# MoE entry of a decoder step: router on the unnormalized residual, the first expert's rows picked on the chip

## The chip, the cores and the metric

The kernel runs on one core of one Trainium2 chip. The metric is the device time of one execution in microseconds. Engines are named as the profile names them: PE is TensorE (PEld its weight loads), DVE is VectorE, ACT is ScalarE, POOL is GpSimd, SP is the sync engine, whose queue issues the weight transfers.

## What is computed

One inference step of a two-layer decoder, in float32, on 256 prompt tokens and 8 x 4 sample tokens: T = 288 token rows of width D = 1024. Layer 0 is a convolution module and a dense SwiGLU, layer 1 sparse attention and a top-2-of-8 mixture of experts (MoE), then a final RMSNorm. The change lies between attention and the first expert:

```python
h = h + out                                  # attention output projection, residual
xn = rmsnorm(h, p['norm_ffn'][i])
h = h + moe_ffn(xn, w_router, wg, wu, wd)

def moe_ffn(x, w_router, wg, wu, wd):
    logits = (xf @ w_router).astype(jnp.float32)
    top_v, top_i = lax.top_k(logits, TOP_K_EXPERTS)
    top_w = jax.nn.softmax(top_v, axis=-1)
    combine = jnp.sum(jax.nn.one_hot(top_i, N_EXPERTS) * top_w[..., None], axis=1)
    for e in range(N_EXPERTS):
        out = out + combine[:, e:e + 1] * swiglu(xf, wg[e], wu[e], wd[e])
```

`rmsnorm(x, g)` is x times 1 / sqrt(mean(x^2) + eps), a factor for each token, times the gain g, one for each channel. D_FF of an expert is 2816.

## The kernel before

The stream is held transposed: `hT` is 128 partitions x (8 channel chunks, 288 tokens). Tokens come in three tiles, `TILES`, of 128, 128 and 32. Each engine runs its own program in order, and semaphores (`wait_ge`, `then_inc`) tie them together; nothing is reordered. A float32 matmul call shows as two PE instructions in the profile, a transpose as one.

**Output projection.** Four weight slots of 256 columns (`START["wout"]`, loop `for j in range(4)`, line 1971) go through the helper `linear` (line 1549). After each chunk VectorE adds two channel chunks of the result from PSUM to `hT` (line 1374).

**Norm and router.** VectorE squares `hT` (line 1094), TensorE sums over channels with a matrix of ones (1518), ScalarE takes the root (723), VectorE the reciprocal (1086) and writes the normalized stream `xnT` (1089). TensorE multiplies it by the router weights `wr`, 24 calls of 8 columns (1983). VectorE ranks the eight logits of each token (1383 to 1394, `mk8` marks the chosen two), TensorE counts with a triangular matrix `before` how many earlier tokens chose each expert (1999, 2002: `pfx`, `count`), and VectorE turns the counts into row numbers of the gather buffer in HBM (1400 to 1432, `ridI`).

**Rows.** TensorE transposes `xnT` back to token rows (1989), ScalarE evicts them to `Xn` (971). GpSimd scatters them by `ridI` to `xg_scratch`, 128 rows for each expert, six indirect DMAs (702). ScalarE's queue loads expert 0's rows from there (`next_rows`, 989), TensorE transposes them (`rows_in`, 2018), ScalarE evicts to `XeT` (986). Beside it TensorE transposes the residual itself to rows (2012, ScalarE 981, `hN`) for the final sum.

**Experts.** Experts run one after the other, with at most `CAPS` rows each (96 for expert 0; 64 to 128 for the others). Those under 128 use `fewer`: eleven units `u` of gate and up matmuls (2099, 2118), each with SiLU on ScalarE (1024), a product on VectorE (1466, into `Hs`), and a turn of the columns (`columns_out`, 2074 and 2076; 1017); then the down projection (2133). While an expert runs, the rows of the next are loaded and turned. Weights come in slots of 1 MB; the SP queue has eleven (`mslots`), filled ahead for expert 0 as slots of the projection come free, then refilled in order, each when the unit that read it is done (`gu_mm`). A counter, `flag`, asks for further rounds when an expert has more rows than its cap.

## Time and profile before

| what | value |
|---|---|
| median of 3 runs | 1818.33 us (1815.42 to 1819.12) |
| profiled execution, its own time | 1818.53 us |
| its span in the trace | 1816.8 us |
| PE / PEld busy | 1649.1 us (91%) / 1210.1 us (67%) |
| DVE, ACT, POOL busy | 383.6, 264.3, 137.5 us |
| mean granted TensorE clock | 0.961 |
| HBM read, written | 450.52 MB, 40.98 MB |

The span is what the trace covers; the execution's own time has some 1.7 us around it. A row of the timeline gives the start in us from the span's start, the length, the engine, the line of the kernel, the operation and how many instructions are merged (x); in square brackets stands how long the engine had been idle before it and what ended that. "PEclk" in a table of windows is the granted share of TensorE's clock: 1.00 is 2.4 GHz, 0.50 is 1.2 GHz. "DMA" is the mean busy share of the 16 DMA engines.

### The profile page before, as it was taken

What the parts mean: (1) busy time and instruction counts of PE and PEld (TensorE: products, weight loads), DVE (VectorE), ACT (ScalarE), POOL (GpSimd) and SP (SyncE); (2) the same over time, 40 slices, a digit from 0 to 9 for tenths busy, and PEclk for the clock granted to TensorE, in tenths of its full rate; (3) what the DMA queues carried; (4) which work ended last, traced back from release to release, by engine and by line L of the source; (5) the groups of instructions that cost most, each with busy time, mean ns of one, the idle gap of its engine ahead of it and who ended that gap; (6) DMA issues with size and microseconds to landing.
All of it is one profiled execution on the core that took longest, in us unless ns stands there. A gap on an engine that the chain in (4) does not pass through costs nothing.

```text
span 1816.8 us, 43051 instructions
## 1 busy us (share of the span) xinstructions
PE 1649.1 (91%) x19124; PEld 1210.1 (67%) x19124; DVE 383.6 (21%) x842; ACT 264.3 (15%) x606; POOL 137.5 (8%) x198
## 2 busy tenths in 40 slices
PE   7869999799999899999888699879997999999982
PEld 5668998577777688666557455469554569845541
DVE  2999002200000200556532110000000000000002
ACT  2001002100000011454530210100010100001011
POOL 0272000030000000203300100000000000000001
PEclk9989999899999999899998799999998999999997
DMA  7965555595457361659966399998999998989995
GB/s 226 239 173 162 188 188 209 154 382 182 132 219 269 125 132 63 263 186 296 332 153 243 143 357 395 390 391 319 356 342 402 382 398 318 338 307 361 395 390 197
DMA packets 274188, 485.94 MB, mean 267 GB/s; under 512 B 32880, under 2 KB 149498, under 8 KB 273368
## 3 DMA queue, kind: packets, MB, share of 16 engines
q1 hardware_dynamic: 244096, 396.72, 63.2%
q0 software_dynamic: 13120, 45.15, 7.1%
q10 hardware_dynamic: 16792, 41.35, 6.6%
q8 instruction: 152, 2.49, 0.6%
q14 instruction: 28, 0.23, 0.0%
HBM read 450.52 MB, written 40.98 MB: 271 GB/s over the span
## 4 chain that ended last, share of the span: by engine, by line
PE 47%; issue 44%; DMA 3%; ACT 3%; DVE 2%; ACTq 1%; another core or an unknown queue 1%; POOL 0%; POOLq 0%; DVEq 0%
PE ps L1549 15%; PE ps L1605 9%; PE ps L1699 5%; PE ps L1721 2%; DMA arena<-in_conv_w_pw 2%; PE ps L1886 2%; PE ps L1744 2%; PE ps L1805 1%; PE ps L1897 1%; PE ps L1953 1%; PE ps L1518 1%; PE ps L1801 1%; ACT arena L951 1%; PE ps L1836 1%
## 5 line engine op out<-in xcount | busy, mean ns | idle before, releaser
L1549 PE MATMUL ps<-arena 128*128 128x288 f32 x1216 | 303.0, 413 | 6.4 <-DMA arena<-in_conv_w_pw 4.6
L1549 PEld LDWEIGHTS ps<-arena 128*128 128x128 f32 x1216 | 234.8, 194 | 73.3 <-DMA arena<-in_conv_w_pw 5.1
L2099 PE MATMUL ps<-arena 128*32 128x256 f32 x4224 | 247.9, 387 | 20.5 <-DMA arena<-in_moe_w_up 19.4
L2099 PEld LDWEIGHTS ps<-arena 128*32 128x32 f32 x4224 | 136.0, 111 | 113.3 <-issue 30.2
L1605 PE MATMUL ps<-arena 64*64 64x128 f32 x4096 | 159.5, 312 | 19.0 <-DMA arena<-in_cmp_w 13.0
L1605 PEld LDWEIGHTS ps<-arena 64*64 64x64 f32 x4096 | 155.4, 248 | 22.9 <-DMA arena<-in_cmp_w 13.4
L2046 PE MATMUL ps<-arena 128*128 128x128 f32 x1408 | 159.3, 276 | 6.5 <-DMA arena<-in_moe_w_gate 6.5
L2046 PEld LDWEIGHTS ps<-arena 128*128 128x128 f32 x1408 | 159.0, 193 | 7.4 <-issue 7.4
L2133 PE MATMUL ps<-arena 128*32 128x256 f32 x2640 | 149.3, 380 | 13.5 <-DMA arena<-in_moe_w_down 13.5
L1466 DVE TENSOR_TENSOR arena<-arena,ps 64x256 f32<-64x256 f32 (+2 forms) x66 | 32.5, 492 | 499.5 <-ACT arena L1024 499.5
L2133 PEld LDWEIGHTS ps<-arena 128*32 128x32 f32 x2640 | 82.7, 109 | 75.7 <-DMA arena<-in_moe_w_down 20.0
L1132 DVE SCALAR_TENSOR_TENSOR arena<-arena 128x256 f32<-128x256 f32 x240 | 119.7, 588 | 0.0
L1699 PE MATMUL ps<-arena 128*128 128x288 f32 x352 | 85.8, 405 | 1.5 <-DVE arena L1172 1.5
L510 POOL DMA_DIRECT2D arena<-in_cache_kv x64 | 45.2, 712 | 469.9 <-PE ps L1777 352.6
L1699 PEld LDWEIGHTS ps<-arena 128*128 128x128 f32 x352 | 66.4, 189 | 20.9 <-DVE arena L1172 2.0
L2056 PE MATMUL ps<-arena 128*128 128x512 f32 x176 | 76.1, 592 | 0.2
L708 POOL DMA_INDIRECT arena<-yg_scratch,arena x6 | 5.5, 921 | 782.1 <-ACTq L1053 780.6
L2056 PEld LDWEIGHTS ps<-arena 128*128 128x128 f32 x176 | 33.2, 189 | 41.9 <-issue 41.9
L2118 PE MATMUL ps<-arena 128*32 128x256 f32 x960 | 54.9, 380 | 0.0
L1456 DVE TENSOR_TENSOR arena<-arena,ps 128x256 f32<-128x256 f32 x22 | 9.3, 421 | 212.9 <-ACT arena L1002 212.9
L1017 ACT ACTIVATE arena<-ps 128x128 f32<-128x128 f32 (+2 forms) x66 | 20.1, 304 | 230.6 <-PE ps L2076 230.6
L947 ACT ACTIVATE arena<-ps 128x1024 f32<-128x1024 f32 x40 | 38.8, 1023 | 50.7 <-PE ps L1886 50.7
(347 smaller groups left out, 1347.1 us busy)
## 6 DMA issues: line engine op xcount, KB each, us to landing
arena<-in_moe_w_gate SPq DMA_DIRECT2D x88, 1024.0 KB, 13.6
arena<-in_moe_w_up SPq DMA_DIRECT2D x88, 1024.0 KB, 12.3
arena<-in_moe_w_down SPq DMA_DIRECT2D x88, 1024.0 KB, 12.1
arena<-in_cache_kv SPq DMA_DIRECT2D x176, 256.0 KB, 5.5
arena<-in_cache_kv POOLq DMA_DIRECT2D x80, 256.0 KB, 7.3
xg_scratch<-arena POOLq DMA_DIRECT2D x26, 512.0 KB, 18.4
arena<-in_conv_w_pw SPq DMA_DIRECT2D x12, 1024.0 KB, 12.0
arena<-in_ffn_w_gate SPq DMA_DIRECT2D x11, 1024.0 KB, 12.1
```

The costliest lines, as they stand in the source:

```text
L510: eng.dma_start(dst, src).then_inc(sem(key_sem(pr, u)), 16)
L947: sc.activation(view(key_slot(g // 10, g % 10), 2, 512), ps[:, bk:bk + 2, :], ACT.Copy)\
L1132: ins = v.scalar_tensor_tensor(out=o, in0=f, scalar=tap, in1=o, op0=ALU.mult, op1=ALU.add)
L1549: ins = mm(dst, w[:, k, c * P:(c + 1) * P], rhs[:, k, :], start=(k == 0), stop=(k == KD - 1))
L1605: ins = mm(ps[64 * kvi:64 * kvi + 64, 2 * (b % 2) + r, 0:P], x[rows, kvi, :, d], w1d[rows, kvi, d, :], start=(d == 0), stop=(d == HD - 1), ...
L1699: ins = mm(ps[:, c, 0:T], w[:, kk, c * P:(c + 1) * P], Hf[:, 2 * k + kk, :], start=(k == 0 and kk == 0), stop=(k == 10 and kk == 1))
L1721: mm(ps[0:n, bk + t, 0:KVC], xnT[:, k, t0:t0 + n], w[:, k, :], start=(k == 0), stop=(k == KD - 1))
L2046: ins = mm(dst, w[k][:, c * P:(c + 1) * P], XeT[:, k, :], start=(k == 0), stop=(k == KD - 1))
L2056: ins = mm(ps[:, 4 + c, :], He[:, 2 * k + kk, :], w[:, kk, 512 * c:512 * (c + 1)], start=(k == 0 and kk == 0), stop=(k == 10 and kk == 1))
L2099: ins = mm(ps[quarter(j), bk, 0:2 * P], XeT[:, k, quarter(g)], pair[m][k], start=(k == 0), stop=(k == KD - 1), skip_group_check=True)
L2118: ins = mm(ps[quarter(j), bk, 2 * P:4 * P], XeT[:, k, quarter(2)], (held, pair)[r][m][k], start=(k == 0), stop=(k == KD - 1), skip_group_c ...
L2133: ins = mm(ps[quarter(j), 4 + g, 0:256], rows(g, k, kk), w[:, kk, 256 * j:256 * (j + 1)], start=(k == 0 and kk == 0), stop=(k == 10 and kk ...
```

## The change

The normalization as a stage of its own is gone. The gain of the norm is multiplied into the router weights once, early in the kernel; the router then runs on `hT`, half of it before the last chunk of the projection, the other half after. The order of the logits of one token does not depend on the token's factor, so ranking runs on the raw logits, and the factor `rcol` enters only in the softmax (`scale`) and where rows are used.

`hT` itself is transposed to rows, once (`rows_turned`, half before the last chunk, half after); ScalarE copies each piece to `hN` and squares it with a running sum (`halfsq`), from which `rcol` comes. Expert 0's rows are not read from HBM: VectorE compares each token's place in expert 0's list (`at0`) with 0 to 95 and multiplies by `rcol`, which gives a matrix `chosen` of 96 columns; TensorE multiplies the rows `hN` by it, 24 calls, which puts expert 0's tokens, transposed and scaled, into PSUM; VectorE evicts them times the gain to `XeT`. The rows for the other experts, `Xn`, are made afterwards by VectorE and scattered as before; expert 1's are loaded from within expert 0's units. The gain of the norm comes in as a row (`gainF`), with the final norm's.

```diff
-            gp.wait_ge(sem("wout_done"), 1)
+            gp.wait_ge(sem("o_mm"), PAIRS)
+            for dst, gain in ((gainF, a["norm_ffn"][1]), (gam, a["norm_final"])):
...
-            norm(3)
-            for t, (t0, n) in enumerate(TILES):
-                act.wait_ge(sem("xr_mm"), t + 1)
...
+            sc.activation(small[:, 7:8], ident[:, 0:1], ACT.Sqrt)
+            for half in range(2):
+                for t, (t0, n) in enumerate(TILES):
+                    act.wait_ge(sem("hn_mm"), 3 * half + t + 1)
+                    rows, cols = ps[0:n, (1, 4)[half] + t, :], slice(512 * half, 512 * half + 512)
+                    sc.activation(hN[0:n, t, cols], rows, ACT.Copy).then_inc(sem("hn_ev"), 1)
+                    sc.activation(Xn[0:n, t, cols], rows, ACT.Square, accum_out=halfsq[0:n, t, half:half + 1])\
+                      .then_inc(sem("hn_sq"), 1)
+            act.wait_ge(sem("norm_sq"), KD + 5)
+            sc.activation(rcol, ssq, ACT.Sqrt, scale=1.0 / D, bias=eps).then_inc(sem("norm_root"), 1)
...
+            sc.activation(small[:, 7:8], ident[:, 0:1], ACT.Silu)
...
-            act.wait_ge(sem("xg_out"), 6 * 16)
-            next_rows(0)
-            rows_in(1)
-            next_rows(1)
...
+                    if n == 0 and u == 5:
+                        act.wait_ge(sem("xg_out"), 6 * 16)
+                        next_rows(1)
...
+            v.tensor_tensor(wr, wr, vec[:, FFN1:FFN1 + KD].unsqueeze(2).to_broadcast([P, KD, NE]), ALU.mult)
...
-            ins.then_inc(sem("wout_done"), 1)
-            dve.wait_ge(sem("wout_done"), 1)
-            norm(3, sqM)
+            v.memset(Hs[0:64], 0.0)
...
+            link(v.scalar_tensor_tensor(out=at0, in0=pfx[:, :, 0], scalar=1.0, in1=mk8[:, :, 0], op0=ALU.add, op1=ALU.mult))
+            link(v.tensor_scalar(at0, at0, -1.0, None, ALU.add))
+            dve.wait_ge(sem("hn_sq"), 6)
+            v.tensor_tensor(ssq, halfsq[:, :, 0], halfsq[:, :, 1], ALU.add).then_inc(sem("norm_sq"), 1)
+            dve.wait_ge(sem("norm_root"), 4)
+            link(v.reciprocal(rcol, rcol))
+            for t, n in tiles:
+                ins = v.tensor_scalar(chosen[0:n, t, :], ps[0:n, 7, 0:C0], at0[0:n, t:t + 1], rcol[0:n, t:t + 1],
+                                      ALU.is_equal, ALU.mult)
+            ins.then_inc(sem("norm_out"), 1)
...
+            dve.wait_ge(sem("xt_mm"), 1)
+            turned = ps[:, 4:6, :].rearrange("p a (b c) -> p (a b) c", c=P)
+            v.tensor_tensor(XeT[:, :, 0:C0], turned[:, :, 0:C0],
+                            vec[:, FFN1:FFN1 + KD].unsqueeze(2).to_broadcast([P, KD, C0]), ALU.mult).then_inc(sem("xe_ev"), 1)
+            dve.wait_ge(sem("gam_in"), 32)
+            for t, n in tiles:
+                v.scalar_tensor_tensor(out=Xn[0:n, t, :], in0=hN[0:n, t, :], scalar=rcol[0:n, t:t + 1], in1=gainF[0:n, :],
+                                       op0=ALU.mult, op1=ALU.mult).then_inc(sem("xr_ev"), 1)
...
             for j in range(4):
+                if j == 3:
+                    route(0, 4)
+                    rows_turned(0)
...
+            route(4, KD).then_inc(sem("rt_mm"), 1)
             rows_turned(1)
+            mm(ps[:, 7, 0:P], ones, before, start=True, stop=True)
...
+            pe.wait_ge(sem("hn_ev"), 6)
+            pe.wait_ge(sem("norm_out"), NO + 5)
+            for c in range(KD):
+                for t, (t0, n) in enumerate(TILES):
+                    ins = mm(ps[:, 4 + c // 4, (c % 4) * P:(c % 4) * P + C0], hN[0:n, t, c * P:(c + 1) * P], chosen[0:n, t, :],
+                             start=(t == 0), stop=(t == 2))
...
-            pe.wait_ge(sem("hn_ev"), 3)
-            rows_in(1)
```

The lines of the changed kernel are 19 to 20 further on for PE and 15 to 20 for DVE. How its instructions stand is shown at three places. A row is line, operation, output and input, shape, and in brackets the semaphores that it waits for; `arena` is all of SBUF, `ps` PSUM.

TensorE at the end of the projection before; line 1549 is the projection's last chunk, 1518 the sums of squares, 1983 the router:

```order
L1549 MATMUL ps<-arena 128x288 [waits ring_full4]
L1549 MATMUL ps<-arena 128x288 x15
L1518 MATMUL ps<-arena 128x288 [waits norm_sq,wout_done]
L1518 MATMUL ps<-arena 128x288 x3
L1518 MATMUL ps<-arena 128x288 [waits norm_sq]
L1518 MATMUL ps<-arena 128x288 x3
L1983 MATMUL ps<-arena 128x8 [waits norm_out] x8
```

And now; 1996 is the router, 2004 the transposes of `hT`, 1568 the last chunk:

```order
L1996 MATMUL ps<-arena 32x8
L2004 MATMUL ps<-arena 128x128 x8
L2004 MATMUL ps<-arena 32x128 x4
L1568 MATMUL ps<-arena 128x288 [waits ring_full4]
L1568 MATMUL ps<-arena 128x288 x15
L1996 MATMUL ps<-arena 128x8 [waits norm_out]
```

Half of the router and half of the transposes moved ahead of the last chunk, and the sums of squares left TensorE.

TensorE ahead of the first expert before; 2012 are the last transposes of `hT`, 2018 those of expert 0's rows, 2099 the expert:

```order
L2012 MATMUL ps<-arena 32x128 [waits hn_ev]
L2012 MATMUL ps<-arena 32x128 x7
L2018 MATMUL ps<-arena 128x128 [waits xe_in,hn_ev]
L2018 MATMUL ps<-arena 128x128 x7
L2099 MATMUL ps<-arena 32x256 [waits ring_full0,ring_full1,gu_ev,xe_ev]
```

And now; 2024 and 2027 are the prefix counts, 2033 the pick, 2119 the expert:

```order
L2024 MATMUL ps<-arena 32x8 x3
L2027 MATMUL ps<-arena 128x8 x3
L2033 MATMUL ps<-arena 128x96 [waits norm_out,hn_ev]
L2033 MATMUL ps<-arena 128x96 x23
L2119 MATMUL ps<-arena 32x256 [waits ring_full0,ring_full1,gu_ev,xe_ev]
```

The wait for a load (`xe_in`) went; in its place stands one for VectorE's `chosen` (`norm_out`) and ScalarE's rows (`hn_ev`).

VectorE after the row numbers before; 1432 writes `ridI`, 1434 to 1438 order the experts:

```order
L1432 CAST arena<-arena 128x6 [waits dve_chain]
L1434 TENSOR_TENSOR arena<-arena 1x64
L1436 TENSOR_TENSOR arena<-arena 1x64 [waits dve_chain]
L1437 TENSOR_REDUCE arena<-arena 1x8 [waits dve_chain]
L1438 TENSOR_SCALAR arena<-arena 1x8 [waits dve_chain]
```

And now; 1446 writes `ridI`, 1449 evicts the picked rows, 1453 makes `Xn`:

```order
L1446 CAST arena<-arena 128x6 [waits dve_chain]
L1449 TENSOR_TENSOR arena<-ps,arena 128x8x96 [waits xt_mm]
L1453 SCALAR_TENSOR_TENSOR arena<-arena 128x1024 [waits gam_in]
L1453 SCALAR_TENSOR_TENSOR arena<-arena 128x1024
L1453 SCALAR_TENSOR_TENSOR arena<-arena 32x1024
L1456 TENSOR_TENSOR arena<-arena 1x64
```

The eviction and the three products came in ahead of the rest of the chain, which ends in the flag and is followed by the first expert's products.

## Rows read from the trace of the kernel before

**Rows 1.** Timeline: start us, us, engine, line, operation, [idle before <-releaser].

```profile
976.09 0.75 DVE L1374 TENSOR_TENSOR arena<-arena,ps 128x576 f32<-128x576 f32 x1 [7.00 <-PE ps L1549]
...
986.99 7.97 PE L1983 MATMUL ps<-arena 128*128 128x8 f32 x48 [4.47 <-DVE arena L1089]
...
994.88 3.52 PE L1989 MATMUL ps<-arena 128*128 128x128 f32 x16
...
995.06 0.17 DVE L1383 COPY arena<-ps 128x16 f32<-128x16 f32 x1 [5.09 <-PE ps L1983]
...
997.40 0.18 DVE L1394 TENSOR_SCALAR arena<-arena 128x24 f32<-128x24 f32 x1
...
998.24 1.11 PE L1999 MATMUL ps<-arena 128*128 128x8 f32 x12
...
1000.31 0.17 DVE L1400 COPY arena<-ps 128x16 f32<-128x16 f32 x1 [2.57 <-PE ps L2002]
...
1004.59 0.17 DVE L1432 CAST arena<-arena 128x6 int32<-128x6 f32 x1
...
1006.68 1.04 POOL L702 DMA_INDIRECT xg_scratch<-arena  x1 [29.00 <-issue]
...
1007.51 0.91 DVE L1459 MEMSET arena<- 64x1024 f32 x1 [0.15 <-issue]
...
1013.05 0.85 POOL L702 DMA_INDIRECT xg_scratch<-arena  x1 [0.30 <-issue]
...
1019.29 1.94 PE L2018 MATMUL ps<-arena 128*128 128x128 f32 x8 [11.62 <-DMA arena<-xg_scratch]
...
1022.34 8.61 PE L2099 MATMUL ps<-arena 128*32 128x256 f32 x128 [1.11 <-ACT arena L986]
...
1028.05 0.42 DVE L1466 TENSOR_TENSOR arena<-arena,ps 64x256 f32<-64x256 f32 x1 [19.63 <-ACT arena L1024]
...
1034.82 3.64 PE L2099 MATMUL ps<-arena 128*32 128x256 f32 x64
...
1035.06 0.37 SPq L607 DMA_DIRECT2D arena<-in_moe_w_up  x1
...
1087.66 1.09 PE L2018 MATMUL ps<-arena 128*128 128x128 f32 x8
```

**Rows 2.** Windows: us, busy (count) of PE, PEld, DVE, ACT, POOL, clock, DMA.

```profile
982.60:986.90 4.30, 0.00 (x0) 0.00 (x0) 2.44 (x3) 1.78 (x2) 0.00 (x0) 1.00 1.00 367
...
988.00:990.00 2.00, 2.00 (x10) 2.00 (x11) 1.97 (x6) 0.00 (x0) 0.00 (x0) 0.50 1.04 387
...
997.00:998.40 1.40, 1.40 (x11) 1.40 (x9) 0.63 (x5) 0.92 (x1) 0.00 (x0) 0.60 0.86 317
...
1002.20:1005.00 2.80, 2.71 (x13) 2.71 (x14) 2.39 (x15) 2.71 (x6) 0.00 (x0) 0.50 0.00 0
...
1024.00:1026.00 2.00, 2.00 (x28) 1.01 (x24) 0.00 (x0) 0.00 (x0) 0.00 (x0) 0.64 0.01 4
```

**Rows 3.** Windows of 20 us in the expert stage, columns as in rows 2.

```profile
1114.00:1134.00 20.00, 20.00 (x350) 11.55 (x346) 1.28 (x3) 2.89 (x8) 0.00 (x0) 1.00 1.05 390
...
1194.00:1214.00 20.00, 12.91 (x116) 12.14 (x117) 0.42 (x1) 0.98 (x2) 0.00 (x0) 0.83 1.05 392
```

**Rows 4.** Costliest groups by line and form: busy us, mean ns, idle before.

```profile
L2046 PE MATMUL ps<-arena 128*128 128x128 f32 x1408 | 159.3, 276 | 6.5 <-DMA arena<-in_moe_w_gate 6.5
...
L1983 PE MATMUL ps<-arena 128*128 128x8 f32 x32 | 6.9, 350 | 4.6 <-DVE arena L1089 4.5
...
L1493 DVE SCALAR_TENSOR_TENSOR arena<-arena 128x1024 f32<-128x1024 f32 x2 | 2.6, 1286 | 0.1
...
L960 ACT ACTIVATE arena<-ps 128x512 f32<-128x512 f32 x20 | 10.0, 590 | 0.0
```

**Rows 5.** Line 1132 on VectorE, 50 to 60 and 100 to 120 us: ns min/median/max.

```profile
L1132 DVE SCALAR_TENSOR_TENSOR arena<-arena x23: 478/481/488, 49.9 to 58.6; 128x256 f32<-128x256 f32 x23
...
L1132 DVE SCALAR_TENSOR_TENSOR arena<-arena x24: 832/872/958, 99.8 to 119.4; 128x256 f32<-128x256 f32 x24
```

More of the change, by code:

```diff
@@ L341, in build @@
         ssq = take(3)
+        halfsq = take(3, 2)
+        rcol = take(3)
+        at0 = take(3)
         rkA = take(3, NE, NE)
@@ L344, in build @@
         HT = He.rearrange("p a b -> p (a b)")
+        C0 = CAPS[0]
+        chosen = HT[:, 0:3 * C0].rearrange("p (t c) -> p t c", t=3)
+        gainF = XeN
+        NO = 3 * KD
         key8 = take(NE)
@@ L692, in _ @@
                     kv_unit(gp, page, pr, u)
-            gp.wait_ge(sem("wout_done"), 1)
-            gain = a["norm_final"]
-            gp.dma_start(gam, bass.AP(tensor=gain.tensor, offset=gain.offset, ap=[[0, P], [1, D]])).then_inc(sem("gam_in"), 16)
+            gp.wait_ge(sem("o_mm"), PAIRS)
+            for dst, gain in ((gainF, a["norm_ffn"][1]), (gam, a["norm_final"])):
+                gp.dma_start(dst, bass.AP(tensor=gain.tensor, offset=gain.offset, ap=[[0, P], [1, D]])).then_inc(sem("gam_in"), 16)
             gp.wait_ge(sem("xg_zero"), 26 * 16)
@@ L1049, in _ @@
                 act.wait_ge(sem("y_put"), YPUT[NE] + 2 * NE * 48)
-                act.wait_ge(sem("xe_in"), (3 * NE + 2) * 16)
+                act.wait_ge(sem("xe_in"), (3 * NE + 1) * 16)
             act.wait_ge(sem("y_put"), YPUT[NE])
-            act.wait_ge(sem("xe_in"), (NE + 2) * 16)
+            act.wait_ge(sem("xe_in"), (NE + 1) * 16)
             act.sem_inc(sem("y_all"), 1)
@@ L1373, in _ @@
                 dve.wait_ge(slot_used, START["wout"] + j + 1)
-                ins = v.tensor_tensor(hT[:, 2 * j:2 * j + 2, :], hT[:, 2 * j:2 * j + 2, :], ps[:, 2 * j:2 * j + 2, 0:T],
-                                      ALU.add)
-            ins.then_inc(sem("wout_done"), 1)
-            dve.wait_ge(sem("wout_done"), 1)
-            norm(3, sqM)
+                if j == 1:
+                    v.memset(halfsq, 0.0)
+                v.tensor_tensor(hT[:, 2 * j:2 * j + 2, :], hT[:, 2 * j:2 * j + 2, :], ps[:, 2 * j:2 * j + 2, 0:T],
+                                ALU.add).then_inc(sem("norm_out"), 1)
+            v.memset(Hs[0:64], 0.0)
             link(v.memset(lg, 0.0))
@@ L1445, in _ @@
             link(v.tensor_reduce(wgt, pick, AXX, ALU.add))
-            link(v.tensor_tensor(key8, ps[:, 5, 24:32], cap8, ALU.subtract))
+            link(v.tensor_tensor(key8, ps[:, 0, 24:32], cap8, ALU.subtract))
             link(v.tensor_reduce(flagf, key8, AXX, ALU.max))
@@ L1458, in experts @@
                      .then_inc(sem("gu_ev"), 1)
-            link(v.memset(Hs[0:64], 0.0))
             def fewer(n, turn, ng):
@@ L1970, in _, with route, rows_turned @@
             pe.wait_ge(sem("ot_ev"), PAIRS)
+            def route(k0, k1):
+                for k in range(k0, k1):
+                    if k % 2 == 0:
+                        pe.wait_ge(sem("norm_out"), NO + k // 2 + 1)
+                    for t, (t0, n) in enumerate(TILES):
+                        ins = mm(ps[0:n, 0, 8 * t:8 * t + 8], hT[:, k, t0:t0 + n], wr[:, k, :], start=(k == 0 and t == 0),
+                                 stop=(k == KD - 1), skip_group_check=True)
+                return ins
+            def rows_turned(half):
+                for t, (t0, n) in enumerate(TILES):
+                    for c in range(4):
+                        ins = tr(ps[0:n, (1, 4)[half] + t, c * P:(c + 1) * P], hT[:, 4 * half + c, t0:t0 + n], ident)
+                    ins.then_inc(sem("hn_mm"), 1)
             for j in range(4):
+                if j == 3:
+                    route(0, 4)
+                    rows_turned(0)
                 w = slot(START["wout"] + j).rearrange("p (k n) -> p k n", k=KD)
@@ L1976, in _ @@
                 ins.then_inc(slot_used, 1 if j < 3 else 1 + M0 - NPRE)
-            pe.wait_ge(sem("wout_done"), 1)
-            norm(3, sqM)
-            for t, (t0, n) in enumerate(TILES):
-                for k in range(KD):
-                    operand(k)
-                    ins = mm(ps[0:n, 4, 8 * t:8 * t + 8], xnT[:, k, t0:t0 + n], wr[:, k, :], start=(k == 0),
-                             stop=(k == KD - 1))
-            ins.then_inc(sem("rt_mm"), 1)
-            def rows_turned(t):
-                t0, n = TILES[t]
-                for c in range(KD):
-                    ins = tr(ps[0:n, 2 * (t % 2) + c // 4, (c % 4) * P:(c % 4 + 1) * P], xnT[:, c, t0:t0 + n], ident)
-                ins.then_inc(sem("xr_mm"), 1)
-            rows_turned(0)
+            route(4, KD).then_inc(sem("rt_mm"), 1)
             rows_turned(1)
+            mm(ps[:, 7, 0:P], ones, before, start=True, stop=True)
             pe.wait_ge(sem("mk_ready"), 1)
```

42 lines of the change are left out of this document (13 added, 29 removed).

## The prediction, made before the changed kernel ran

> **What bounds the kernel now.** I read the chain of waits first, then the timeline of the stretch that the diff touches, then table after table of windows. The page's chain is nearly all TensorE work and issue, so the end is set by TensorE and by the weights it streams. In 20 us windows the expert stage is of two kinds: TensorE full at a DMA share above 1 (1114 to 1134), or TensorE waiting (12.9 of 20 us busy at 1194 to 1214) while the DMAs run at 392 GB/s [rows 3]. So that stage moves as a block: it ends earlier only if it starts earlier, and its start is the first expert's first matmul.
>
> The timeline shows that start held up. The last chunk of the output projection is added to the residual at 976.09, and the first expert matmul runs at 1022.34 [rows 1]: **46.25 us** with no expert matmul in them. The weight stream stands still too: the eleven slots are filled, and the next transfer is issued at 1035.06, when the first two units are done [rows 1]. Inside the 46 us the reader is to see a row of hand-overs: normalization until 986.99, router matmuls, ranking, prefix counts, row numbers at 1004.59, then the scatter's six issues (1006.68 to 1013.9), the load back and eight transposes at 1019.29, and the eviction [rows 1].
>
> **The change part by part.** S is the end of the projection's last chunk; each term is what passes on the path.
>
> *Inserted ahead of S.* Half the router (12 calls, 24 instructions) and 12 transposes now stand before the last chunk. At the full clock 12 eight-column instructions took 1.11 us (at 998.24), 0.092 each, and 8 transposes 1.09 us (at 1087.66), 0.136 each [rows 1]: 24 x 0.092 + 12 x 0.136 = **3.8 us**. At the lower clock it would be 7.97 / 48 = 0.166 and 1.94 / 8 = 0.24 [rows 1], 6.9 us. I take the full clock, since TensorE has just run three chunks of the projection without a gap. ScalarE's six PSUM passes for this half lie beside the chunk.
>
> *Projection to router sums.* Gone are squares, their sums, root, reciprocal and scaling: 976.84 to 986.99, 10.1 us, and half of the router's 7.97 [rows 1]. Left are the other 24 router instructions, 2.2 us, with VectorE's add (0.75) and the moved memset (0.91) [rows 1] beneath them: **2.3 us** with the hand-over, 4.1 at the low clock.
>
> *Ranking* is unchanged: 995.06 to 997.58 [rows 1], **2.6 us**. The other 12 transposes and one matmul (2 us) lie under it. *Prefix counts*: 998.24 to 1000.31 [rows 1], **2.1 us**.
>
> *New on VectorE.* After the two copies (0.3) come two small operations (0.4), one sum (0.2), ScalarE's root of three columns, a reciprocal (0.2) and three one-hot products of 128x96 out of PSUM. Such small operations take 0.17 to 0.18 [rows 1]; a product lies between 0.17 (128x16) and 0.75 (128x576) [rows 1], by length 0.27. The root is under the 0.59 of a 128x512 pass [rows 4]; I take 0.4 with hand-overs. Sum **2.4 us**. The squares must be there: three tiles, a copy and a square of 128x512 each, at 0.59 to 0.9 a pass (ends of an estimate: the copy of [rows 4], and half as much again for the sum), give 3.6 to 4.5 us after the first turned tile at S + 2.9, so S + 6.5 to 7.4, against S + 7.7 when VectorE asks. Hidden, by 0.3 us at worst.
>
> *The pick.* 24 calls, 48 instructions, 128-wide weights, 96 columns. At the full clock the nearest is the 128-column form, 159.3 / 1408 = 0.113 [rows 4]; at the low clock the 8-column form, 6.9 / 32 = 0.215 [rows 4]. Ends: 5.4 and 10.3 us. Which clock? The granted clock was 0.50 from 988 to 990, after TensorE had stood idle from 982.6 to 986.9; it rose to 1.00 at the end of the transposes that began at 994.88 (0.60 over 997.0 to 998.4), and again some 3 us after the first expert had begun (0.64 over 1024 to 1026); the transposes from 1002.2 to 1005 stayed at 0.50 [rows 2]. After S TensorE has idle gaps and short work for nine us, so I expect the pick to start low and to rise on the way: 18 instructions at 0.215 and 30 at 0.113, with 0.3 for the end, **7.6 us**.
>
> *Eviction.* 128x768 by VectorE: 0.75 x 768 / 576 = **1.0 us** [rows 1], 1.1 with hand-overs. VectorE reaches it in time: the row-number chain (1000.31 to 1004.76 without the copies, 4.2 us [rows 1]) runs under the pick, even at 5.4.
>
> *Gone:* the scatter, the load, eight transposes and an eviction ahead of the first expert (1004.76 to 1022.34, 17.6 us [rows 1]); also the 24 rows-of-residual transposes.
>
> Path from the old S: 3.8 + 2.3 + 2.6 + 2.1 + 2.4 + 7.6 + 1.1 = **21.9 us instead of 46.25: 24.3 gained**. Then three corrections. The first 128 expert instructions took 8.61 us at a clock that rose on the way, where 64 take 3.64 at the full one [rows 1]; after the pick I expect it risen: **1.3 gained**. The load of expert 1's rows (0.5 MB) was made while the stream stood still and now falls in it: 0.52 MB / 390 GB/s [rows 3] = **1.4 lost** (0 if a unit's wait covers it). The router weights' scaling, one small VectorE operation ahead of a norm for which TensorE waits: **0.2 lost**.
>
> Edits costed at nothing, and their cover. The last seven prefetched slots are asked for 3.8 us later, behind the chunk; the first four of them are needed only at the third unit, 30 us after that issue. The gain vectors' loads, moved ahead of the projection, are awaited only after the eviction. The scatter and its three products stay off the path: VectorE does the products (3 x 1.29 [rows 4]), the rest of the row chain (1004.76 to 1007.36, 2.6 [rows 1]) and the first unit's 0.42 [rows 1], done 6.9 us after the first expert matmul; TensorE asks at 7.3. That cover is 0.4 us thick. ScalarE's wait for the scatter stands behind six units, some 35 us after the first expert matmul; the scatter needs 1.3 + 7.2 + a few us.
>
> Sum: -24.3 - 1.3 + 1.4 + 0.2 = **-24.0**. The profiled execution took 1818.53 us (span 1816.82), 0.2 above the median of the runs, so no correction: **1794.5 us**.
>
> **The rivals.** *Low clock throughout.* The pick all at 0.215 (+2.7), the second router half and the prefix at the low prices (+1.8 and about 1), the first expert unrisen (+1.3); or the inserted piece cools TensorE and costs the chunk behind it 2 to 3 us. For it: a low clock held from 1002.2 to 1005 under steady transposes [rows 2]. Against: two rises some 3 us after work resumed. About 1798 to 1804, middle **1801**.
>
> *VectorE and GpSimd in each other's way.* The three products, with two SBUF inputs, now run beside the scatter's issues. The same 128x256 operation took 481 ns beside GpSimd's DMA issues (50 to 60 us) but 872 beside its tensor operations (99.8 to 119.4) [rows 5]. By the second price the products last 3.1 us longer, the 0.4 us cover is gone, TensorE stands 2.7 us at its first turn of columns; and a scatter pushed 3 us later falls half into the weight stream (288 rows x 2 x 4 KB = 2.36 MB, 3 us at 390 GB/s). **1797 to 1800.5.** The Trainium skill, "SBUF — State Buffer", section "SBUF: two separate sides", holds that the two engines share a port pair as an exclusive lock, taken by a VectorE operation with two SBUF inputs only against a GpSimd operation that reads SBUF. The 872 agrees; that the issues left 481 untouched speaks for the forecast, but those were plain DMA issues, and these are indirect ones, for which no row stands.
>
> *Slower than before: ScalarE blocked on the scatter.* The wait for the scatter now sits inside the first expert's units. If each of the six scatter DMAs, one after the other, waits for the stream's batch of four 1 MB slots (10.8 us at 390 GB/s), the last lands 68 us after the first expert matmul; the units stand from 35 on, 33 lost: **1827**. It decides against the kernel from 9.4 us each on. Against it: the issues are over some 2 us before the stream resumes.
>
> *No effect*: the first expert waits for something else, as weights: **1818**. Against: the chain above names each releaser.
>
> **How the numbers follow.** Forecast 0.62, low clock 0.19, VectorE and GpSimd 0.12, slower 0.04, no effect 0.03. The low end takes the pick at 5.4 and the load covered: 1790.9, say 1790. The high end takes in most of the low-clock case: 1802. That leaves out the last two and a part of each side, under 0.2. Faster by over 0.2% (3.6 us, about what a measurement can tell here from no change): 0.93; within: 0.03; slower: 0.04.
>
> **What would show it.** In the profile of the changed kernel: the last projection chunk ends near 980 instead of 976; the pick's 48 instructions begin some 9.4 us later and take 5.4 to 10; the first expert matmul runs near 998; the first weight issue after the filled slots comes near 1009.5; and the stretch from there to the end is as long as before within 2 us. The forecast is wrong if the pick starts later than 992 (ScalarE's squares late), if TensorE stands for VectorE in the first unit, or if the later stretch grows by what the start gained.

## The result and the profile after

The changed kernel takes **1803.27 us** in the median (1800.54 to 1808.29) against 1817.92 beside it (1815.42 to 1819.12): ratio 0.9923, 95% interval 0.9904 to 0.9941. It is faster, by about 0.8%, well clear of 0.2%. Forecast were 1794.5, with a range of 1790 to 1802: the direction is right, some 9 us of the gain are missing, and the time lies 1.3 us above the range. The profiled execution took 1803.56, its span is 1801.9.

The timeline of the stretch (start us, us, engine, line, operation, [idle before <-releaser]) answers to [rows 1]. Lines: 1996 router, 2004 transposes of the residual, 1568 projection, 2024 prefix counts, 2033 the pick, 2119 the first expert, 1449 the eviction, 1453 the products for the scatter, 709 the scatter, 2094 the first turn of columns.

```profile
965.79 2.81 PE L1996 MATMUL ps<-arena 128*128 128x8 f32 x24
968.53 2.82 PE L2004 MATMUL ps<-arena 128*128 128x128 f32 x12
971.14 8.24 PE L1568 MATMUL ps<-arena 128*128 128x288 f32 x32
979.42 0.76 DVE L1379 TENSOR_TENSOR arena<-arena,ps 128x576 f32<-128x576 f32 x1 [12.68 <-PE ps L1568]
982.09 0.18 DVE L1386 COPY arena<-ps 128x16 f32<-128x16 f32 x1 [0.82 <-PE ps L1996]
984.91 1.36 PE L2024 MATMUL ps<-arena 128*128 128x8 f32 x12
987.23 0.17 DVE L1403 COPY arena<-ps 128x16 f32<-128x16 f32 x1 [2.46 <-PE ps L2027]
989.72 14.17 PE L2033 MATMUL ps<-arena 128*128 128x96 f32 x48 [2.60 <-DVE arena L1413]
1003.93 0.96 DVE L1449 TENSOR_TENSOR arena<-ps,arena 128x768 f32<-128x768 f32 x1 [10.21 <-PE ps L2033]
1004.80 3.66 DVE L1453 SCALAR_TENSOR_TENSOR arena<-arena 128x1024 f32<-128x1024 f32 x3
1004.94 9.25 PE L2119 MATMUL ps<-arena 128*32 128x256 f32 x128 [1.05 <-DVE arena L1449]
1007.01 1.17 POOL L709 DMA_INDIRECT xg_scratch<-arena  x1 [66.92 <-DVE arena L1453]
1014.12 0.33 PE L2094 MATMUL ps<-arena 128*128 128x128 f32 x1
```

The row to see is the pick: 14.17 us, nearly half of the whole stretch. Windows of TensorE (stretch, length, busy and count, granted clock, DMA share, GB/s) tell the clock; they answer to [rows 2]:

```profile
968.60:971.40 2.80, 2.80 (x13) 0.50 0.68 266
972.00:979.00 7.00, 7.00 (x31) 1.00 0.00 0
989.80:996.80 7.00, 7.00 (x25) 0.50 1.05 385
996.80:1003.80 7.00, 7.00 (x25) 0.50 0.49 180
1005.00:1009.00 4.00, 4.00 (x40) 0.50 0.07 27
1010.00:1014.00 4.00, 4.00 (x80) 1.00 0.90 351
```

The pick ran at 0.50 (1.2 GHz) from its first to its last instruction, and so did the first half of the first expert behind it. In the same timeline TensorE's weight loads (PEld) of the pick show a pattern that repeats for each of the eight channel chunks; the row below them, from the listing of that line, sums its idle time in us and the times:

```profile
994.99 0.93 PEld L2033 LDWEIGHTS ps<-arena 128*128 128x128 f32 x4 [0.17 <-issue]
996.08 0.50 PEld L2033 LDWEIGHTS ps<-arena 32*128 32x128 f32 x2 [0.17 <-issue]
```

```profile
  issue: 5.2, 16
```

Four loads on 128 rows, 0.17 us of nothing, two loads on 32 rows, 0.17 us of nothing. The 5.2 us are one wait of 2.66 ahead of the pick and fifteen of these gaps, 2.5 us.

**What belongs to the change.** In this execution the output projection began at 940.71, in the one before at 943.06. All that differs ahead of it is the small scaling of the router's weights and the issue of the two gain loads just before it, and over the thirteen profiles of the changed kernel and its variants that start lies anywhere between 939.6 and 948.0. I therefore count from the projection's first matmul, for terms too small for the spread of the runs. From there the first expert matmul comes after 79.28 us before and **64.23** after (-15.05); its first 128 instructions take 8.61 and 9.25 (+0.64); the rest to the span's end 785.85 and 787.71 (+1.86). Sum: **-12.55 us** made by the change in this pair of executions; 2.35 of what the pair differs by lie ahead of it.

### The profile page after: what moved, and what is told of

The parts are those of the page before. It is cut to its first block, busy times and chain, and to the rows that moved or that the text cites. A ratio compares the mean times of both kernels' runs of the same rounds, so it can differ in the third digit from the quotient of the medians.

```text
span 1801.9 us, 43068 instructions
## 1 busy us (share of the span) xinstructions
PE 1653.5 (92%) x19126; PEld 1213.0 (67%) x19126; DVE 381.2 (21%) x845; ACT 264.4 (15%) x619; POOL 138.1 (8%) x199
## 3 DMA queue, kind: packets, MB, share of 16 engines
q8 instruction: 152, 2.49, 0.6%
## 4 chain that ended last, share of the span: by engine, by line
PE 47%; issue 43%; DMA 3%; ACT 3%; DVE 2%; ACTq 1%; another core or an unknown queue 1%; POOL 0%; SPq 0%; POOLq 0%; DVEq 0%
PE ps L1568 15%; PE ps L1624 9%; PE ps L1718 5%; PE ps L1740 2%; DMA arena<-in_conv_w_pw 2%; PE ps L1763 2%; PE ps L1905 2%; PE ps L1824 1%; PE ps L1972 1%; PE ps L1916 1%; PE ps L1820 1%; PE ps L2033 1%; ACT arena L958 1%; DMA arena<-in_cache_kv 1%
```

## The experiments

The theory after the first look: the pick lost the gain, for two reasons that hang together, the change between calls on 128 and on 32 rows, and the clock. The rivals: the clock alone, lowered by the idle 2.6 us ahead; the pick's short instructions as such; its columns; three calls in a row that add into one place. The other terms that came out high (the inserted piece, the first expert, the later stretch) have runs of their own.

All profiles in one table, us, read as above. Inserted: the add behind the last chunk, less the 33.03 us after the projection's start where it stood before the change.

| kernel | inserted | pick | first expert after the projection's start | its first 128 | rest | start to end |
|---|---|---|---|---|---|---|
| before | 0 | | 79.28 | 8.61 | 785.85 | 873.74 |
| the change | 5.68 | 14.17 | 64.23 | 9.25 | 787.71 | 861.19 |
| the change, once more (e10) | 4.06 | 14.17 | 62.21 | 8.40 | 786.61 | 857.22 |
| e1, order | 5.75 | 8.30 | 59.40 | 8.50 | 786.66 | 854.56 |
| e2, unread products | 5.73 | 9.57 | 59.69 | 9.88 | 786.85 | 856.42 |
| e3, all behind | 0 | 14.18 | 64.21 | 9.14 | 788.72 | 862.07 |
| e4, early load | 3.91 | 14.18 | 63.44 | 9.33 | 787.02 | 859.79 |
| e5, e1 and e2 | 3.91 | 5.87 | 57.42 | 8.80 | 787.85 | 854.07 |
| e6, all edits | 5.80 | 5.73 | 55.96 | 7.11 | 786.64 | 849.71 |
| e7, 8 columns | 5.72 | 11.83 | 61.93 | 8.76 | 786.62 | 857.31 |
| e8, 128 rows | 5.73 | 8.45 | 58.57 | 7.11 | 789.11 | 854.79 |
| e9, four loads | 5.68 | 14.17 | 64.23 | 9.25 | 790.31 | 863.79 |
| e11, padded | 5.74 | 8.09 | 59.19 | 7.11 | 787.29 | 853.59 |
| e12, two gaps filled | 5.63 | 5.73 | 56.65 | 7.84 | 787.55 | 852.04 |

### The pick in another order (e1)

```
-for c in range(KD):
-    for t, (t0, n) in enumerate(TILES):
-        ins = mm(ps[:, 4 + c // 4, (c % 4) * P:(c % 4) * P + C0], hN[0:n, t, c * P:(c + 1) * P], chosen[0:n, t, :],
-                 start=(t == 0), stop=(t == 2))
+for ts in ((0, 1), (2,)):
+    for c in range(KD):
+        for t in ts:
+            n = TILES[t][1]
+            ins = mm(ps[:, 4 + c // 4, (c % 4) * P:(c % 4) * P + C0], hN[0:n, t, c * P:(c + 1) * P],
+                     chosen[0:n, t, :], start=(t == 0 and c % 4 == 0), stop=(t == 2), skip_group_check=True)
```

> The changed kernel with the pick in another order: first the 16 calls on the two tiles of 128 rows, for all eight channel chunks, then the 8 calls on the tile of 32 rows. Nothing else differs. In the changed kernel the pick took 14.17 us for 48 instructions at the granted clock 0.50, and TensorE's weight loads stood idle twice in each of the eight chunks, 0.17 us at a time, where the number of rows changes. Theory A, the change of form costs these gaps: 14 of the 16 go, the pick takes 14.17 - 14 x 0.17 = 11.8 us and the kernel about 1801. Theory B, the clock is the whole of it and an instruction costs what its 128-wide weight load costs at that clock: the pick stays at 13.9 to 14.3 us and the kernel at 1803.

Timeline and TensorE's windows, columns as above:

```profile
993.99 8.30 PE L2035 MATMUL ps<-arena 128*128 128x96 f32 x48 [2.59 <-DVE arena L1413]
1003.34 8.50 PE L2121 MATMUL ps<-arena 128*32 128x256 f32 x128 [1.05 <-DVE arena L1449]
```

```profile
994.00:999.00 5.00, 5.00 (x24) 0.50 1.05 385
999.40:1002.20 2.80, 2.80 (x25) 1.00 1.04 385
1003.40:1006.00 2.60, 2.60 (x28) 0.50 0.05 18
```

Measured: pick 8.30 us, kernel 1799.82, ratio 0.9879 (0.9849 to 0.9909). That interval touches the changed kernel's, so the argument rests on the profile. Both expectations were too high for the pick: A counted only the gaps (11.8), B nothing. The same 48 instructions, in another order, cost about 0.21 us each at 0.50 (5.00 / 24) instead of 0.295, **and the clock rose inside the pick**, at 999.4, where it stayed down through 14 us of the old order. At 1.00 they cost 0.112 each (2.80 / 25). Behind the pick the clock fell again, while TensorE waited for the eviction, and the first expert began at 0.50: 8.50 us.

### Unread products ahead of the pick (e2)

```
+pe.wait_ge(sem("hn_sq"), 3)
+for r in range(5):
+    mm(ps[:, 1, 0:288], ident, hT[:, r % KD, 0:288], start=True, stop=True)
 pe.wait_ge(sem("hn_ev"), 6)
 pe.wait_ge(sem("norm_out"), NO + 5)
```

> The changed kernel with five fp32 products of 128x288 that nothing reads, on TensorE, between the prefix counts and the pick, where it stood idle for 2.6 us (987.1 to 989.7) and the granted clock fell to 0.50. At the full clock they last some 2.4 us and fit the gap. Theory B, the idle gap lowered the clock and the pick paid for it: the clock stays at 1.00, the pick takes about 14.17 / 2 = 7.1 us, the first 128 instructions of the first expert some 7.3 instead of 9.25, and the kernel is 9 us faster, about 1794. Theory C, the pick's own short instructions lower the clock whatever stood ahead of them, as the transposes ahead of the last chunk did at 968.4: the clock falls within the pick, which takes 10 to 13 us, and the kernel takes 1799 to 1802. If the five products run at 0.50 they last 4.8 us and delay the pick by 2.2.

```profile
989.08 2.69 PE L2031 MATMUL ps<-arena 128*128 128x288 f32 x10
991.75 9.57 PE L2036 MATMUL ps<-arena 128*128 128x96 f32 x48
1002.37 9.88 PE L2122 MATMUL ps<-arena 128*32 128x256 f32 x128 [1.05 <-DVE arena L1449]
```

```profile
991.80:997.60 5.80, 5.80 (x36) 1.00 1.05 387
998.00:1001.20 3.20, 3.20 (x12) 0.50 1.05 389
```

Measured: 9.57 us, kernel 1801.87, ratio 0.9893 (0.986 to 0.9927). Theory C: the pick just below its 10 to 13, the kernel within its 1799 to 1802. The idle gap did lower the clock in the changed kernel (at 988.9, with TensorE idle since 987.1): with it filled the pick begins at 1.00. But the clock falls again inside the pick, 5.9 us after its start, and the first expert starts cold. That this fall is the alternation's is not shown: in e12, below, the reordered pick began at 1.00 too, and the clock fell 5.8 us after its start, just as it ended. At 1.00 an instruction of this order costs 0.161 us (5.80 / 36), against 0.112 in e1's.

### What an instruction of the pick pays for (e7, e8)

e7 takes 8 of the 96 columns; e8 keeps the order and the three calls into one place, and makes all of them 128 rows high.

```
-hN[0:n, t, c * P:(c + 1) * P], chosen[0:n, t, :]
+hN[0:n, t, c * P:(c + 1) * P], chosen[0:n, t, 0:8]
```

> The changed kernel with the pick on 8 of its 96 columns (expert 0 then works on rows that were not picked, so its output is left out of the comparison); order and number of the calls as in the changed kernel. It tells what one instruction of the pick pays for. If columns set the price, 96 columns at 0.50 cost more than 8: the pick falls from 14.17 to 48 x 0.17 to 0.215, 8 to 10.3 us. If the weights and the change between 128 and 32 rows set it, it stays within 1 us of 14.2.

```
-hN[0:n, t, c * P:(c + 1) * P], chosen[0:n, t, :]
+hN[:, t % 2, c * P:(c + 1) * P], chosen[:, t % 2, :]
```

> The changed kernel with the pick's third product of each channel chunk taken from the first tile of 128 rows again in place of the tile of 32 rows (expert 0's rows come out wrong): the same 24 calls in the same order, three into one place, but all of 128 rows. Theory, the change between 128 and 32 rows is what was dear: 48 instructions at about 0.16 at the clock 0.50, 7.9 us, or less where the clock rises. Rival, three calls in a row that add into the same place are what was dear: about 14 us as in the changed kernel.

The pick in the timeline of e7, with a window over it; then e8's pick and first expert, two windows of e8, and the idle time of its weight loads (`issue: 5.2, 16` in the changed kernel):

```profile
992.64 11.83 PE L2033 MATMUL ps<-arena 128*128 128x8 f32 x48 [2.60 <-DVE arena L1413]
```

```profile
992.70:1004.40 11.70, 11.70 (x48) 0.50 0.92 339
```

```profile
989.48 8.45 PE L2033 MATMUL ps<-arena 128*128 128x96 f32 x48 [2.60 <-DVE arena L1413]
998.98 7.11 PE L2119 MATMUL ps<-arena 128*32 128x256 f32 x128 [1.05 <-DVE arena L1449]
```

```profile
989.50:995.40 5.90, 5.90 (x28) 0.50 1.05 386
995.60:997.90 2.30, 2.30 (x21) 1.00 1.05 386
```

```profile
  issue: 2.7, 1
```

e7 fell between its two expectations: a twelfth of the columns still costs 0.246 each (11.83 / 48) at 0.50, so columns are 0.05 of the 0.295. e8 settles the rest: the same order, the same additions into one place, only no change of rows, and the pick takes 8.45 us with a rise on the way; the fifteen gaps of the loads are gone, and the one wait ahead of the pick is left. It isn't the additions; **it is the change between 128 and 32 rows**. The Trainium skill, "TensorEngine Tiling (Array Packing)", section "Key Properties", says that switching the tiling mode drains TensorE. The 0.17 us gaps at each change and the difference between e8 and the changed kernel agree. Here the change cost 0.295 - 0.21 = 0.085 us on each of 48 instructions, 4 us in all at the low clock, of which the gaps seen are 2.5. The rest of the 5.7 to 5.9 us between the changed kernel and e1 or e8 is the rise that the alternating order didn't get. That the order also holds the clock down rests on a count: in six profiles the alternating pick began at 0.50 (e7 among them), and it stayed there to its end each time; of one height, it rose 5 to 6 us after the pick's start in all three that began low (e1, e8, e11). Why, no run shows.

### Both edits, and the gap behind (e5, e12)

e5 is e1 and e2 together; e12 adds two more unread products behind the pick, under VectorE's eviction.

```
 ins.then_inc(sem("xt_mm"), 1)
+for r in range(2):
+    mm(ps[:, 1, 0:288], ident, hT[:, r, 0:288], start=True, stop=True)
```

> Both edits of the pick at once: the 16 calls on 128 rows first, then the 8 on 32 rows, and the five unread products of 128x288 between the prefix counts and the pick. Each alone shortened the pick, from 14.17 to 8.30 (order) and 9.57 us (unread products). Theory, the alternation of 128 and 32 rows costs time per instruction and also takes the clock down: without it the clock stays at 1.00 through the whole pick, 48 instructions at the 0.09 to 0.10 that the reordered pick showed in its second half, 4.4 to 5.0 us, and the first expert matmul comes 9 us earlier than in the changed kernel. Rival, the pick's short instructions let the clock fall after some 6 us in any order: 5 us all the same if it ends before, else up to 8. The kernel: 1794 by the theory, 1798 by the rival.

> The reordered pick with five unread products ahead of it and two behind it, under VectorE's eviction; the insertion ahead of the projection's last chunk and expert 1's load as in the changed kernel. Theory, wide products in both gaps keep the granted clock up: pick 5.7 us, first 128 expert instructions 7.1, first expert matmul 56 to 57.5 us after the projection's first matmul, some 10 us less than the changed kernel, 1793. If the five products ahead run at 0.50, as in one of the two profiles so far, they last 5.2 us and the first expert matmul comes 2.5 us later, 1795.

e5, then e12 with one window:

```profile
992.67 5.17 PE L2031 MATMUL ps<-arena 128*128 128x288 f32 x10
997.63 5.87 PE L2038 MATMUL ps<-arena 128*128 128x96 f32 x48
```

```profile
988.11 2.69 PE L2031 MATMUL ps<-arena 128*128 128x288 f32 x10
990.77 5.73 PE L2038 MATMUL ps<-arena 128*128 128x96 f32 x48
996.44 2.14 PE L2042 MATMUL ps<-arena 128*128 128x288 f32 x4
998.51 7.84 PE L2126 MATMUL ps<-arena 128*32 128x256 f32 x128
```

```profile
996.80:999.90 3.10, 3.10 (x20) 0.50 1.05 386
```

Measured: e5 1793.5 us, 0.9861 (0.9839 to 0.9882); e12 1795.76, 0.9883 (0.9862 to 0.9903). The pick at 1.00 costs 5.73 / 48 = 0.119 an instruction, 5.7 us: above the 4.4 to 5.0 of e5's expectation, which took e1's best stretch for the whole. In e5 the five products themselves ran at 0.50, since the clock had fallen under the second half of the transposes (at 987.8): they lasted 5.17 us and held the pick up by 2.4 (VectorE had its factors ready at 995.20, the pick began at 997.63), about what it won over e1's (8.30 to 5.87). The clock rose as they ended, at 998.1, so that the pick ran at 1.00. This profile is of the slowest of e5's six runs (1802.92; the others 1792.1 to 1795.2); what its products did in the others is not shown. In e12 they ran at 1.00, and the clock fell at the pick's end instead, at 996.6, for 3.4 us, so that the first expert's first 128 instructions took 7.84 and not 7.1. The new order, too, doesn't hold the clock through what follows it.

### Padded to 128 rows (e11)

```
     v.memset(halfsq, 0.0)
+    v.memset(chosen[:, 2, :], 0.0)
+    v.memset(hN[:, 2, :], 0.0).then_inc(sem("hn_zero"), 1)
...
+if half == 0 and t == 2:
+    act.wait_ge(sem("hn_zero"), 1)
...
-hN[0:n, t, c * P:(c + 1) * P], chosen[0:n, t, :]
+hN[:, t, c * P:(c + 1) * P], chosen[:, t, :]
```

> The changed kernel with the third tile of the pick padded to 128 rows: VectorE writes zeros over that tile of the residual's rows and of the one-hot factors between the projection's adds, and the pick's 24 calls, in their old order, all take 128 rows. No unread products. With a third product of 128 rows in place of the 32 the pick took 8.45 us, the clock was still 1.00 at the first expert, and its first 128 instructions took 7.11. Theory, the change between 128 and 32 rows is the cause of the miss in the pick: 8.3 to 8.6 us, the first expert matmul 58.4 to 58.8 us after the projection's first matmul (64.2 in the changed kernel), 1795 to 1797. Rival, writing the zeros (0.7 to 1.3 us on VectorE) comes in the way of an add: 1 us later.

```profile
958.09 0.91 DVE L1382 MEMSET arena<- 128x1024 f32 x1 [0.16 <-issue]
958.92 0.69 DVE L1383 TENSOR_TENSOR arena<-arena,ps 128x576 f32<-128x576 f32 x1
990.25 8.09 PE L2037 MATMUL ps<-arena 128*128 128x96 f32 x48 [2.60 <-DVE arena L1417]
999.40 7.11 PE L2123 MATMUL ps<-arena 128*32 128x256 f32 x128 [1.05 <-DVE arena L1453]
```

```profile
990.30:995.40 5.10, 5.10 (x24) 0.50 1.05 387
995.60:998.30 2.70, 2.70 (x25) 1.00 1.05 386
```

Measured: **1796.0 us**, ratio 0.9886 (0.9862 to 0.991), as expected; the changed kernel beside it (e10) took 1805.02, and the intervals of the two do not overlap. No work is taken away (a third more rows go through TensorE), no product is unread, and the pick is 6.1 us shorter; the clock is at 1.00 from its second half on and through the first expert's 7.11. The zeros (0.14 and 0.91 us) do come in the way of the second add, as the rival had it: it begins 18.71 us after the projection's start, 17.53 in the changed kernel. But nothing waits for that add: the router behind the last chunk begins at 38.57 here, 38.51 in the changed kernel. The first expert came 0.4 us later than the expectation's upper end, because the prefix counts fell to the low clock (3.4 us here, 2.2 in the changed kernel).

### The inserted piece (e3, e10)

```
 for j in range(4):
-    if j == 3:
-        route(0, 4)
-        rows_turned(0)
...
-route(4, KD).then_inc(sem("rt_mm"), 1)
+route(0, KD).then_inc(sem("rt_mm"), 1)
+rows_turned(0)
 rows_turned(1)
```

> The changed kernel without the split: the whole router (48 instructions) and all 24 transposes stand behind the last projection chunk. In the changed kernel the half that stands ahead took 5.68 us off the path's start (2.81 router, 2.82 transposes, and 0.5 more in the chunk, at a clock that fell to 0.50), where 3.8 was predicted. Behind the chunk the second router half grows by 2.2 us at the full clock and the ranking begins that much later, while the 24 transposes lie under the ranking (2.5) and the prefix; 24 transposes need 3.3 us at the full clock, 5.8 at the low one, and the squares of ScalarE (six passes pairs, 7 us and more) then end about 4 us later than VectorE asks for them. Theory split pays: 5.7 saved, 2.2 to 2.8 for the router, 3 to 5 for the squares that now come late, the kernel the same within 1 us. Theory split costs: the squares stay hidden, and the kernel is 2 to 3 us faster.

```profile
972.46 6.03 PE L1996 MATMUL ps<-arena 128*128 128x8 f32 x48
978.41 5.38 PE L2004 MATMUL ps<-arena 128*128 128x128 f32 x24
```

Measured: 1802.46 us, 0.9905 (0.9878 to 0.9932). The first expert comes 64.21 us after the projection's start, 64.23 in the changed kernel: against that profile the split ahead of the last chunk brought **nothing**. What it takes off behind the chunk it pays ahead. The squares were not late here (six pairs of passes end at 986.0, VectorE asks at 986.8), so the first expectation named the wrong price for the right sum: VectorE had the ranking done at 981.1, and TensorE began the prefix counts at 984.02, behind its 24 transposes.

e10 is the changed kernel again, no edit.

> The changed kernel once more, nothing altered, for the spread of its terms: the pick again at 0.50 from its first to its last instruction, 14.1 to 14.2 us; the first expert matmul 63.4 to 64.2 us after the first matmul of the output projection; the piece ahead of the last projection chunk 5.7 us, or 3.9 where the granted clock falls after the transposes instead of among them; 1803 us. If the pick's clock rises in this execution, the clock's part of the miss is chance and not the order of the calls.

```profile
968.84 1.53 PE L2004 MATMUL ps<-arena 128*128 128x128 f32 x12
```

Median 1805.02 us, 0.9933 (0.9915 to 0.9952). The pick's 14.17 us are no accident. The first expert came after 62.21 us, 1.2 before the expectation's lower end: the clock stayed up through the inserted piece and fell only at 985.5, behind the prefix counts. In this profile the split was worth 2.0 us against e3's 64.21. The inserted piece has two forms: the 12 transposes take 1.53 us at 1.00 or 2.5 to 2.8 where the clock falls among them, and the chunk behind starts cold in the second case. Of the eleven profiles with the piece as in the changed kernel eight cost 5.6 to 5.8 us and three 3.9 to 4.1.

### Expert 1's row load (e4, e9)

```
-if n == 0 and u == 5:
+if n == 0 and u == 0:
```

> The changed kernel with ScalarE's wait for the scatter, and its load of expert 1's rows (0.5 MB), behind the first unit of the first expert instead of the sixth. The DMAs stood idle from about 1016 to 1019, between the scatter and the next weights; the load was issued at 1041.70, in the saturated stream, and the stretch from the first weight issue after the filled slots to the end was 1.9 us longer than before the change. Theory, the load in the stream costs these 1.9: it is issued at about 1016, lands before 1020, and the kernel is 1 to 2 us faster. Rival, the 1.9 has another cause (the later stretch waits elsewhere): no change beyond 0.5 us.

```
 if n == 0 and u == 5:
     act.wait_ge(sem("xg_out"), 6 * 16)
+    for r in range(3):
+        act.dma_start(Xn[:, r, :], xg_dram[P:2 * P, :]).then_inc(sem("again"), 16)
     next_rows(1)
+if n == 0 and u == 10:
+    act.wait_ge(sem("again"), 3 * 16)
```

> The changed kernel with the load of expert 1's rows (0.52 MB) issued together with three more loads of the same rows into a buffer that is free, whose landing is awaited five units later. The stretch from the end of the first 128 expert instructions to the span's end was 785.9 us before the change and 786.6 to 789.1, mean 787.7, in the seven profiles with the load behind the sixth unit. Theory, every byte put into the weight stream lengthens it (0.52 MB at 390 GB/s = 1.34 us a load): the stretch grows by 4.0 to about 791.7, the kernel to 1807. Rival, units that wait for TensorE cover the load, and the 1.8 us of that stretch come from elsewhere: 786.6 to 789.1 as before, 1803.

The load in e4, then the loads in e9:

```profile
1015.00 0.35 ACTq L993 DMA_DIRECT2D arena<-xg_scratch  x1
```

```profile
1043.51 2.10 ACTq L1028 DMA_DIRECT2D arena<-xg_scratch  x3
```

e4: 1805.49 us, 0.9928 (0.99 to 0.9957); its load went out ahead of the stream, and the last stretch is 787.02, inside the 786.6 to 789.1 of the others: inconclusive. e9: 1805.76 us, 0.9935 (0.9911 to 0.9959), last stretch 790.31, which is 2.8 above the mean of the ten other profiles with one load behind the sixth unit (787.5), and outside their spread. Three loads cost about 2.8 us, 0.9 each: between the theory's 1.34 and the rival's nothing, on one profile. The medians do not show it (1805.02 for the changed kernel in e10). If that profile holds, a load costs a third less than priced. The other 0.7 to 1.0 us of the longer stretch stay unexplained; there is but one profile of before to set against them.

### All edits (e6)

e6 is e12 with the transposes between the two halves of the last chunk and the load behind the first unit.

> A candidate: the reordered pick and the five unread products; two more unread products behind the pick, while VectorE evicts it; the first 12 transposes of the residual between the two halves of the last projection chunk instead of ahead of it; and expert 1's row load behind the first unit. By the theory that wide products keep the granted clock up: the pick 4.4 to 5.0 us, the first 128 instructions of the first expert 7.3 instead of 9.25, the piece inserted ahead of the projection's end 4.3 instead of 5.7, the later stretch up to 1 us shorter: 12 to 14 us less than the changed kernel, about 1790. If the clock falls anyway in the eviction or the transposes, 9 to 10 us less, 1794.

```profile
997.12 5.73 PE L2039 MATMUL ps<-arena 128*128 128x96 f32 x48
1003.95 7.11 PE L2127 MATMUL ps<-arena 128*32 128x256 f32 x128
```

1797.05 us, 0.9878 (0.9857 to 0.9898), above both figures expected (1790 and 1794). From the projection's start to the end it is the shortest, 849.71 us, 11.5 less than the changed kernel; but its profiled execution began the projection only at 947.99, and the median of its runs can't be told from those of e5, e11 and e12. The transposes moved into the chunk ran at 1.00 (1.47 us), yet the chunk's first half, right behind the router calls, ran cold instead: 5.80 inserted, nothing saved.

## Why the prediction missed

It foretold -24.0, or -24.2 without the 0.2 that it took as lost ahead of the projection; the profiled pair shows -12.55 from the projection on (and 2.35 ahead of it, which the change doesn't explain). By its own steps, from the old end of the projection's last chunk to the first expert matmul (predicted, measured):

| step | predicted | measured | off by |
|---|---|---|---|
| inserted ahead | 3.8 | 5.68 | +1.9 |
| to the router sums | 2.3 | 2.67 | +0.4 |
| ranking | 2.6 | 2.82 | +0.2 |
| prefix counts | 2.1 | 2.32 | +0.2 |
| new on VectorE | 2.4 | 2.49 | +0.1 |
| the pick | 7.6 (5.4 to 10.3) | 14.21 | **+6.6** |
| eviction | 1.1 | 1.01 | -0.1 |
| sum | 21.9 | 31.20 | +9.3 |

Behind it: the first expert's first 128 instructions, 1.3 gained by forecast, 0.64 lost (+1.9); the later stretch, 1.4 lost by forecast, 1.86 measured (+0.5).

**The step that failed is the pick**, more than half of the miss, and its upper bound with it: 10.3 us was to hold whatever the clock did. I counted "48 instructions, 128-wide weights, 96 columns" and priced them by rows whose calls were all 128 rows high [rows 4]. Sixteen of the 48 are 32 rows high and stand between the others. For calls of one height the prices of the prediction hold: 0.215 and 0.113 taken, 0.21 and 0.112 measured in e1; and so does its picture of the clock, which starts low and rises on the way: e1, e8 and e11 give 8.1 to 8.45 us for the 7.6. With that the forecast would have been met within its range: e11 is the change with only this taken away, and takes 1796.0. A sign against the rise was misread: of the "two rises some 3 us after work resumed" one came late. TensorE had resumed at 986.99, and the clock, down from 988 on, was up again only at the end of the transposes behind the router, some 11 us after work resumed [rows 1, rows 2], with TensorE busy all the while.

**The clock behind and ahead.** The 1.3 us gained on the first expert needed the pick's rise, and the clock to stay up while VectorE evicts: 7.11 us where it did (e6, e8, e11; 7.3 foretold). In e1, e5 and e12 the pick had risen or begun high, the clock fell within 1.5 us of its end all the same, and the first expert took 8.50, 8.80 and 7.84; elsewhere it was 8.4 to 9.9. The inserted piece was priced at the full clock, because three chunks of the projection had just run; the prediction's second price, 6.9, was the nearer one in eight profiles of eleven (in the other three 3.9 to 4.1 agree with the 3.8), and against e3 the split was worth nothing in the changed kernel's profile, 0.8 and 2.0 us in e4 and e10, where the clock stayed up.

**Right:** the chain of the hand-overs; the small VectorE operations; the squares beneath the ranking; the scatter and its products off the path. The later stretch moved as a block, within 2 us.

**The rivals.** "Low clock throughout" came nearest, and its 1798 to 1804 hold the result, but not for its reasons alone. Of the places that it named the pick and the first expert ran low and the inserted piece lost the clock; the second router half (2.67) and the prefix counts (2.32) were near the full price, the chunk behind the inserted piece cost 0.5 more and not 2 to 3, and the pick lay 3.9 above its own low price of 10.3. It had 0.19, and the range was cut at 1802 inside it. VectorE and GpSimd did not collide where they met, which was little: the issues began at 1007.01, the last product ran from 1007.2 to 1008.46, and only the first issue fell beside it. The products took 1.27 to 1.28 us each, against 1.29 [rows 4], that issue 1.17 against 1.04 before [rows 1], and TensorE's first turn of columns (line 2094, 1014.12) shows no wait. By the Trainium skill, "SBUF — State Buffer", section "SBUF: two separate sides", GpSimd operations that read SBUF and two-input VectorE operations exclude each other; the 872 ns of [rows 5] agree. The one overlap with an indirect issue shows no slower product. ScalarE was not blocked: in e4 the wait stood five units earlier and TensorE shows no wait for it, in e6 one of 0.37 us.

## What to carry to other kernels

When a loop walks over tiles of unequal height, look at the heights in call order before pricing it by a row of equal calls: here the change between 128 and 32 rows cost more than the short tile's whole work. Group the calls by height, or pad the short tile with zeros; either brought 6 us of 14. And where a term depends on the granted clock, its price at the low clock is the bound that the range must hold, for that term and for the work right behind it together.

## What the runs showed of the hardware

- fp32 calls that alternate between 128 and 32 rows: 0.295 us an instruction at 1.2 GHz and 0.161 at 2.4, against 0.21 and 0.108 to 0.119 for calls of one height in a row; TensorE's loads stand for 0.17 us at each change at 1.2 GHz. A load on 32 rows isn't cheaper than one on 128 (0.50 / 2 and 0.93 / 4 us).
- The clock stayed at 0.50 through 14.17 us in which TensorE was busy without a break, in the alternating order, in five profiles, and through 11.83 us of the same order with 8 columns (e7).
- Unread products in a gap of TensorE kept the clock up where it was up when they began: 2.69 us for ten instructions in e2, e6 and e12. In e5 they began at 0.50, took 5.17 us, and the clock rose as they ended.
- Two executions of the same stretch can differ by where in it the clock falls: 1.6 to 1.8 us on the inserted piece, 1.2 on the prefix counts.
